# A new order of the small jobs in an attention loop: gate, cached values, gate in every head, and ScalarE's own transfers

## The chip, the cores and the metric

The kernel runs on all 8 cores of one Trainium2 chip, four cores on each of two dies. Every core runs the same program on its share of the rows. The metric is the device time of the slowest core in microseconds (us). A core has five engines with instruction queues of their own: PE (matrix multiplication, with its weight loads), DVE (elementwise work and reductions), ScalarE (ACT: activation functions and copies), POOL (GpSimd) and SP, which only issues transfers (DMA). They meet through semaphores alone. Transfers can be put into the queues of SP, POOL or ScalarE. Sums of products are built in eight PSUM banks.

## The reference

One layer of a streaming encoder for two groups of requests: 2048 new frames of one prompt, and 32 new frames of a running stream (the sample) with 2048 cached keys and values. In short:

```
h      = LayerNorm(x)
x_a, b, c, z_a, q, k, v, f, z_b, merge = split(h @ w_in)
y_a    = b * causal_conv3(c * x_a) * silu(z_a)
logits = q.k / 8 + cumsum(logsigmoid(f))[t] - cumsum(logsigmoid(f))[s],  masked to s <= t
y_b    = softmax(logits) @ v * silu(z_b)                # 8 heads of 64 columns
g_a, g_b = sigmoid(merge)                               # 1024 columns each
y      = LayerNorm(1.19 * h + (g_a * (y_a @ w_proj_a) + g_b * (y_b @ w_proj_b)) @ w_out)
```

All arithmetic is float32. The kernel gets that precision by splitting each operand into a high and a low part (`_hi`, `_lo`) of a type that PE multiplies fast, and by three matmuls for each product (the helper `three`, lines 668 to 670: high by high, high by low, low by high).

## The kernel before

Each core owns 16 query rows of every block of 128 prompt frames (256 rows, `OWN`) and 4 of the 32 sample frames. It first normalises all rows and computes keys and values of the whole prompt, then multiplies its own rows by the weight tiles of the other projections. A weight tile is 128 x 1024 floats (512 KB). SP loads it into a raw buffer (`load_w`), ScalarE rounds it to the high part (`split_w`, L1075), DVE subtracts to get the low part (`low_w`, L1358). Three slots hold split tiles, so a tile can be split when the tile three before it has been used.

The tiles have an order, the list `KINDS`. Its last 24 are not used ahead of attention but inside its loop, as work between the dependent steps: 16 gate tiles (`g`, 8 k-steps of three matmuls with 260 columns, in three parts of 3, 3 and 2 k-steps, one part to a unit) and 8 tiles of cached values of the sample (`cv`, two parts, one to a unit, each of two matmuls with 512 columns). Before, all gates come first (three units each, units 0 to 47) and then all cached values (two units each, units 48 to 63).

The loop has 64 units, 8 for each head. In unit u (head h = u // 8, step g = u % 8) PE does, in this order: the logits of two blocks of keys for the query rows that see them (L903, L904, ended by the mask matmul L906), a piece of a maximum (`max_piece`, L849), the part of a gate or of cached values, the weighted sum of values of unit u - 2 (`weigh`), and in some units a small transposition (`turn_neg`, L856). ScalarE computes exponents twice from the logits (L1232, L1235), evicts a finished gate (L1199), copies a finished head's output (`copy_o`, L1246), reads the transposed maxima (`read_neg`, L1171) and splits a weight. DVE reads the maximum (`read_max`, L1510 or L1507), subtracts for the low part of the exponents (`low_p`, L1613), splits the weight's low part, and for pairs of heads inverts the sums (`invert_sums`, L1619) and multiplies them in (`heads_out`, L1626 to L1630). All engines walk through the units in the program's order.

The maximum is a bound for the softmax: six pieces for each head, taken two heads ahead, in steps 5, 6, 7 and 0, 1, 2 of the loop (`MAX_AT`); for head 1 in units 0 and 1. One bank serves all pieces, so PE's next piece waits until DVE has read the one before. In step 3 (`NEG_AT`) the negated maxima of the next head are transposed by PE, read by ScalarE into `neg_rows` and brought into two rows of `q_main` by two transfers of 1 KB on POOL's queue (`load_q_rows`, L1822). The first logits of that head wait for them. POOL also copies keys (`copy_k`) and carries the heads' sums (`store_sums`, `spread_sums`).

Which tile is split in which unit is the table `SPLIT_AT`: one unit after the slot came free. SP's queue follows the same table: once a raw buffer has been split, it loads the next tile into it. A gate is evicted one unit after its last part (`EVICT_AT`), and two banks take turns for gates.

Behind the loop come the tail of the sample (`sample_heads`, `fold_sample`, `sample_gate`), the projections of both mixers with the gates (`proj_half`), the output matmuls and the last LayerNorm. SP stores y_prompt in four pieces, and the sample's rows ahead of the last two of them (L657, L661).

## Time and profile before

| | |
|---|---|
| median of 3 runs | 530.32 us (529.46 to 532.17) |
| the profiled execution | 534.42 us |
| its span, slowest core (core 6) | 532.6 us |
| spans of the 8 cores | 521.4 to 532.6 us |
| PE busy | 503.5 us, 95% of the span |
| DVE busy | 350.7 us, 66% |
| ScalarE busy | 217.5 us, 41% |
| POOL busy | 118.9 us, 22% |

The span runs from the first to the last instruction of the slowest core; the execution's own time holds 1.8 us more. Keys, values and the projections ahead of attention take the first 320 us, the loop goes from there to about 464 us, projections and outputs follow until 518 us, and the rest is the last normalisation and the stores. A busy PE is not a PE at full speed: the clock that it is granted has two levels, and matmuls at the lower one count as busy too.

### The profile page before, as it was taken

What the parts mean: (1) busy time and instruction counts of PE and PEld (TensorE: products, weight loads), DVE (VectorE), ACT (ScalarE), POOL (GpSimd) and SP (SyncE); (2) the same over time, 40 slices, a digit from 0 to 9 for tenths busy, and PEclk for the clock granted to TensorE, in tenths of its full rate; (3) what the DMA queues carried; (4) which work ended last, traced back from release to release, by engine and by line L of the source; (5) the groups of instructions that cost most, each with busy time, mean ns of one, the idle gap of its engine ahead of it and who ended that gap; (6) DMA issues with size and microseconds to landing.
All of it is one profiled execution on the core that took longest, in us unless ns stands there. A gap on an engine that the chain in (4) does not pass through costs nothing. (4 is left out here: it accounts for less than half of the span.)

```text
span 532.6 us, 10287 instructions; the slowest of 8 cores (521.4 to 532.6 us)
## 1 busy us (share of the span) xinstructions
PE 503.5 (95%) x4043; PEld 482.6 (91%) x4043; DVE 350.7 (66%) x684; ACT 217.5 (41%) x441; POOL 118.9 (22%) x202
## 2 busy tenths in 40 slices
PE   6998999999999999989999998999999997999981
PEld 2998999999999999989998998999999975899981
DVE  5895656465665744147798876666886875879644
ACT  4632213133322233144555554556465564666200
POOL 1041322222221413057810200121133131000103
PEclk9999999999999999989999997999999997899995
DMA  7849595959687574999999976448866898456002
GB/s 222 299 65 155 158 101 156 151 175 189 135 133 123 104 99 77 161 230 261 249 303 256 339 214 162 126 133 237 223 181 188 241 195 265 156 205 198 1 2 80
DMA packets 51596, 92.53 MB, mean 174 GB/s; under 512 B 8174, under 2 KB 34246, under 8 KB 50524
## 3 DMA queue, kind: packets, MB, share of 16 engines
q1 hardware_dynamic: 49372, 89.28, 70.0%
q0 software_dynamic: 2176, 2.60, 2.2%
q8 instruction: 32, 0.52, 0.5%
q14 instruction: 16, 0.13, 0.1%
HBM read 70.34 MB, written 19.72 MB: 169 GB/s over the span
## 5 line engine op out<-in xcount | busy, mean ns | idle before, releaser
L668 PE MATMUL bank<-sb_own_h_hi,sb_w_hi 128*128 128x260 f32 (+1 forms) x320 | 94.7, 296 | 0.0
L1358 DVE TENSOR_TENSOR sb_w_lo<-sb_w_raw,sb_w_hi 128x1024 fp32r<-128x1024 f32 x64 | 78.1, 1221 | 23.9 <-ACT sb_w_hi L1075 23.8
L669 PE MATMUL bank<-sb_own_h_lo,sb_w_hi 128*128 128x260 f32 (+1 forms) x320 | 93.1, 291 | 0.0
L670 PE MATMUL bank<-sb_own_h_hi,sb_w_lo 128*128 128x260 f32 (+1 forms) x320 | 93.1, 291 | 0.0
L668 PE MATMUL bank<-sb_wv_hi,sb_h_hi 128*128 128x256 f32 (+3 forms) x272 | 79.6, 293 | 2.4 <-DVE sb_h_lo L1365 2.4
L670 PE MATMUL bank<-sb_wv_hi,sb_h_lo 128*128 128x256 f32 (+3 forms) x272 | 77.9, 286 | 0.0
L669 PE MATMUL bank<-sb_wv_lo,sb_h_hi 128*128 128x256 f32 (+3 forms) x272 | 77.6, 285 | 0.0
L1075 ACT ACTIVATE sb_w_hi<-sb_w_raw 128x1024 fp32r<-128x1024 f32 x64 | 67.8, 1059 | 21.2 <-PE bank L670 15.9
L668 PE MATMUL bank<-sb_h_hi,sb_wk_hi 128*128 128x256 f32 (+1 forms) x256 | 73.0, 285 | 1.8 <-DVE sb_h_lo L1365 1.8
L669 PE MATMUL bank<-sb_h_lo,sb_wk_hi 128*128 128x256 f32 (+1 forms) x256 | 73.7, 288 | 0.0
L670 PE MATMUL bank<-sb_h_hi,sb_wk_lo 128*128 128x256 f32 (+1 forms) x256 | 73.3, 286 | 0.0
L669 PEld LDWEIGHTS bank<-sb_own_h_lo,sb_w_hi 128*128 128x128 f32 x320 | 61.9, 193 | 1.8
L668 PEld LDWEIGHTS bank<-sb_own_h_hi,sb_w_hi 128*128 128x128 f32 x320 | 62.2, 194 | 0.4 <-DVE sb_w_lo L1358 0.2
L670 PEld LDWEIGHTS bank<-sb_own_h_hi,sb_w_lo 128*128 128x128 f32 x320 | 61.9, 193 | 0.0
L668 PEld LDWEIGHTS bank<-sb_wv_hi,sb_h_hi 128*128 128x128 f32 (+1 forms) x272 | 51.0, 188 | 3.2 <-DVE sb_h_lo L1365 2.8
L668 PEld LDWEIGHTS bank<-sb_h_hi,sb_wk_hi 128*128 128x128 f32 x256 | 49.4, 193 | 2.0 <-DVE sb_h_lo L1365 2.0
L669 PEld LDWEIGHTS bank<-sb_wv_lo,sb_h_hi 128*128 128x128 f32 (+1 forms) x272 | 51.1, 188 | 0.2
L670 PEld LDWEIGHTS bank<-sb_wv_hi,sb_h_lo 128*128 128x128 f32 (+1 forms) x272 | 51.0, 187 | 0.2
L1107 ACT ACTIVATE sb_v_own<-bank 32x256 f32<-32x256 f32 x34 | 12.8, 376 | 90.9 <-DMA d_values_lo<-sb_v_stage_lo 58.6
L669 PEld LDWEIGHTS bank<-sb_h_lo,sb_wk_hi 128*128 128x128 f32 x256 | 49.1, 192 | 0.0
L670 PEld LDWEIGHTS bank<-sb_h_hi,sb_wk_lo 128*128 128x128 f32 x256 | 48.8, 191 | 0.0
L1232 ACT ACTIVATE sb_probs_hi<-bank 128x512 fp32r<-128x512 f32 (+3 forms) x64 | 26.3, 411 | 50.9 <-PE bank L906 50.1
(268 smaller groups left out, 1181.3 us busy)
## 6 DMA issues: line engine op xcount, KB each, us to landing
sb_w_raw<-w_tiles SPq DMA_DIRECT2D x67, 512.0 KB, 8.3
sb_x<-x SPq DMA_DIRECT2D x16, 512.0 KB, 7.5
d_values_hi<-sb_v_stage_hi SPq DMA_DIRECT2D x8, 528.0 KB, 8.8
d_values_lo<-sb_v_stage_lo SPq DMA_DIRECT2D x8, 528.0 KB, 13.0
sb_values_hi<-d_values_hi SPq DMA_DIRECT2D x8, 528.0 KB, 7.4
sb_values_lo<-d_values_lo SPq DMA_DIRECT2D x8, 528.0 KB, 8.9
sb_k_main<-d_keys_hi SPq DMA_DIRECT2D x8, 512.0 KB
sb_k_cross<-d_keys_lo SPq DMA_DIRECT2D x8, 512.0 KB, 8.5
```

The source lines that it names most:

```text
L668: pe.matmul(out, w[0], x[0], start=first, stop=False)
L669: pe.matmul(out, w[0], x[1], start=False, stop=False)
L670: return pe.matmul(out, w[1], x[0], start=False, stop=last)
L1075: act.activation(to, of[:, :, :], ACT.Copy).then_inc(w_hi, 1)
L1107: act.activation(vown[t % 2][o, half * ATT // 2:(half + 1) * ATT // 2], of[o], ACT.Copy)
L1232: act.activation(high, logit, ACT.Exp).then_inc(p_hi, 1)
L1358: dve.tensor_tensor(lo, raw_of(n)[0][:, :, :], hi.bitcast(F32), ALU.subtract).then_inc(w_lo, 1)
```

## The change

The order of the small jobs in the loop changes, together with the tables that hang on it. Every head gets a gate in steps 0 to 2, cached values in steps 3 and 4, and a gate in steps 5 to 7. Splits move to steps 4, 7 and 1. Gates have one bank, which is evicted in the unit of the last part; the other bank sums the cached values through all heads. The maxima of head 1 move one unit later. The pair's sums are inverted in step 3 and multiplied in in step 4, and in odd heads ScalarE copies the output in step 5. ScalarE itself issues the transfers of the q rows and of the sample's output rows. The new values are loaded ahead of the loop. The sample's heads are formed at the loop's end, and half of the first projection comes between the last weights. In the last normalisation ScalarE adds the epsilon while it copies the variance, and POOL multiplies the gain in earlier.

```diff
...
-            ("c", 3), ("b", 3)] + [("g", i) for i in range(2 * KT)] + [("cv", i) for i in range(NB // 2)])
+            ("c", 3), ("b", 3)] + [x for h in range(H) for x in (("g", 2 * h), ("cv", h), ("g", 2 * h + 1))])
...
-MAX_AT = {0: [(1, 4)], 1: [(1, 5)]}
+MAX_AT = {1: [(1, 4)], 2: [(1, 5)]}
...
-NEG_AT = {2: 1} | {NG * (h - 1) + 3: h for h in range(2, H)}
+NEG_AT = {3: 1} | {NG * (h - 1) + 3: h for h in range(2, H)}
...
-    return {"g": 3 * j + 2, "cv": 3 * 2 * KT + 2 * j + 1}.get(kind, -1)
+    return {"g": NG * (j // 2) + (7 if j % 2 else 2), "cv": NG * j + 4}.get(kind, -1)
...
-SPLIT_AT = {u: [m for m in range(N_PRE + 2, N_IN) if last_unit(m - RING) + 1 == u] for u in range(UNITS + 2)}
-for _i, _u in enumerate((59, 60, 61, 62, 64)):
-    SPLIT_AT[_u].append(N_IN + _i)
+SPLIT_AT = {u: [] for u in range(UNITS + 2)}
+for _m in range(N_PRE + 2, N_IN):
+    SPLIT_AT[NG * ((_m - N_PRE) // 3 - 1) + (4, 7, 9)[(_m - N_PRE) % 3]].append(_m)
+for _i in range(RING + 2):
+    SPLIT_AT[60 + _i].append(N_IN + _i)
...
-EVICT_AT = {last_unit(m) + 1: m for m in range(N_PRE, N_IN) if KINDS[m][0] == "g"}
+EVICT_AT = {last_unit(m): m for m in range(N_PRE, N_IN) if KINDS[m][0] == "g"}
...
-    g_bank, cv_bank = bank[1:3], bank[1]
+    g_bank, cv_bank = bank[2], bank[1]
...
-        return g_bank[j % 2] if kind == "g" else in_bank[OWN_TILES.index(m) % 3]
+        return g_bank if kind == "g" else in_bank[OWN_TILES.index(m) % 3]
...
+                  23: lambda: load_v(0), 26: lambda: load_new_values(), 28: lambda: load_km(2)}
...
-            if u == NG:
-                load_new_values()
...
-            if n:
-                sp.wait_ge(s_out, 1)
-                sp.dma_start(y_sample, y_row[:, :]).then_inc(y_out, 16)
...
-                    pe.wait_ge(*((g_done, j - 1) if j >= 2 else released(OWN_TILES[OWN_TILES.index(N_PRE) - 3])))
+                    pe.wait_ge(*((g_done, j) if j else released(OWN_TILES[OWN_TILES.index(N_PRE) - 3])))
...
-            if m == N_PRE + 2 * KT and b == 0:
+            if j == 0 and b == 0:
                 pe.wait_ge(vnew_in, 32)
                 pe.wait_ge(pT_lo, 2)
-                pe.wait_ge(g_done, 2 * KT - 1)
...
+        def proj_half(i, x, ks=(0, QT)):
...
             s = SLOT_OF[m]
-            if x == 0:
+            if ks[0]:
+                pass
+            elif x == 0:
...
-            for k in range(QT):
+            for k in range(*ks):
...
+            if u == UNITS:
+                fold_sample()
+            if u == UNITS + 1:
+                proj_half(0, 0, (0, 2))
+            if u >= 2:
+                weigh(u - 2)
+            if u in NEG_AT:
+                turn_neg(NEG_AT[u])
+
...
         spread_last_sums(H - 2)
-        proj_half(0, 0)
+        proj_half(0, 0, (2, QT))
         spread_last_sums(H - 1)
-        fold_sample()
         proj_half(1, 0)
         proj_half(2, 0)
...
             if h >= 2:
                 act.wait_ge(q_rows[h % 2], 32 * (h // 2))
             act.activation(neg_rows[h % 2][:, :], neg_bank[0:4, 0:P], ACT.Copy).then_inc(neg_read, 1)
+            if h == 0:
+                act.wait_ge(qm_ones, 1)
+            act.wait_ge(neg_read, h + 1)
+            for i in range(2):
+                act.dma_start(qm[HD + 2 + i:HD + 3 + i, h, :].bitcast(F32).rearrange("a (t q) -> a t q", q=P),
+                              neg_rows[h % 2][2 * i:2 * i + 2, :].bitcast(F32)).then_inc(q_rows[h % 2], 16)
...
-            if h and g == (4 if h % 2 else 2):
+            if h and g == (5 if h % 2 else 2):
                 copy_o(h - 1)
...
-        act.activation(s_var[:, :], mean_bank[:, 2 * SOWN:3 * SOWN], ACT.Copy).then_inc(s_read, 1)
+        act.activation(s_var[:, :], mean_bank[:, 2 * SOWN:3 * SOWN], ACT.Copy, bias=EPS).then_inc(s_read, 1)
         act.wait_ge(s_turned, 1)
         act.activation(y_row[:, :], row_bank[0:KT * SOWN, 0:P], ACT.Copy).then_inc(s_out, 1)
+        act.wait_ge(s_out, 1)
+        act.dma_start(y_sample, y_row[:, :]).then_inc(y_out, 16)
...
+        def sample_heads():
+            dve.wait_ge(tile_done, KINDS.index(("cv", NB // 2 - 1)) + 1)
+            dve.wait_ge(late_in, 32)
+            dve.wait_ge(s_step, 3)
+            dve.scalar_tensor_tensor(out=hcols[:, :], in0=cv_bank[0:2 * SROWS, :], scalar=s_rcp, in1=hcols[:, :],
+                                     op0=ALU.mult, op1=ALU.mult).then_inc(osm_done, 1)
...
-            if g == 1 and h >= 3 and h % 2:
+            if g == 3 and h >= 3 and h % 2:
                 invert_sums((h - 3) // 2)
-            if g == 2 and h >= 3 and h % 2:
+            if g == 4 and h >= 3 and h % 2:
                 heads_out((h - 3) // 2)
             if g == 0 and h >= 4 and h % 2 == 0:
                 low_yb((h - 4) // 2)
...
+            if u == UNITS - 2:
+                sample_heads()
+            if u == UNITS + 1:
+                sample_gate()
...
         copy_k(0)
-        load_q_rows(0)
         copy_k(1)
-        load_q_rows(1)
         for h in range(H):
             if h + 2 < H:
                 copy_k(h + 2)
-                if h % 2:
-                    store_sums(h)
-                load_q_rows(h + 2)
-                if h % 2 == 0:
-                    store_sums(h)
+                store_sums(h)
                 spread_sums(h)
...
+        pool.wait_ge(late_in, 32)
+        gain_c, shift_c = (ln_cols[:, i, :].unsqueeze(2).broadcast_to([P, KT, SOWN]) for i in range(2))
+        pool.wait_ge(s_calc, 2)
+        pool.tensor_tensor(y_cen[:, :, :], y_cen[:, :, :], gain_c, ALU.mult).then_inc(s_calc, 1)
         pool.wait_ge(s_read, 2)
-        pool.tensor_scalar(s_var[:, :], s_var[:, :], EPS, None, ALU.add).then_inc(s_calc, 1)
-        pool.wait_ge(s_calc, 3)
         pool.tensor_tensor(s_rstd[:, :], s_var[:, :], power[:, :].broadcast_to([P, SOWN]), ALU.pow).then_inc(s_calc, 1)
         pool.wait_ge(s_calc, 4)
         pool.tensor_tensor(y_cen[:, :, :], y_cen[:, :, :], per_token(s_rstd), ALU.mult).then_inc(s_calc, 1)
-        pool.wait_ge(late_in, 32)
-        gain_c, shift_c = (ln_cols[:, i, :].unsqueeze(2).broadcast_to([P, KT, SOWN]) for i in range(2))
         pool.wait_ge(s_calc, 5)
-        pool.tensor_tensor(y_cen[:, :, :], y_cen[:, :, :], gain_c, ALU.mult).then_inc(s_calc, 1)
-        pool.wait_ge(s_calc, 6)
         pool.tensor_tensor(y_cen[:, :, :], y_cen[:, :, :], shift_c, ALU.add).then_inc(s_calc, 1)
...
```

## Rows read from the trace of the kernel before

**Rows 1.** The page's head, PE's busy time and the weight split of DVE.
```profile
span 532.6 us, 10287 instructions; the slowest of 8 cores (521.4 to 532.6 us)
...
PE 503.5 (95%) x4043; PEld 482.6 (91%) x4043; DVE 350.7 (66%) x684; ACT 217.5 (41%) x441; POOL 118.9 (22%) x202
...
L1358 DVE TENSOR_TENSOR sb_w_lo<-sb_w_raw,sb_w_hi 128x1024 fp32r<-128x1024 f32 x64 | 78.1, 1221 | 23.9 <-ACT sb_w_hi L1075 23.8
```
**Rows 2.** Waits of PE, 285 to 470 us: for whom, us in total, times, longest.
```profile
PE bank L903 <- DMA sb_q_main<-sb_neg_rows: 3.8, 1, 3.8
PE bank L849 <- DVE sb_piece_max L1510: 2.0, 2, 1.4
PE bank L668 <- DVE sb_probs_lo L1613: 0.7, 1, 0.7
```
**Rows 3.** Windows: stretch, length, busy us by engine, PEclk, share of DMA, GB/s.
```profile
48.80:50.70 1.90, 0.09 (x2) 0.08 (x1) 1.90 (x5) 1.85 (x5) 0.00 (x0) 1.00 0.45 154
50.90:54.30 3.40, 3.40 (x18) 3.40 (x18) 3.26 (x6) 0.41 (x2) 2.02 (x3) 0.51 0.75 110
...
446.90:457.10 10.20, 10.20 (x51) 8.49 (x50) 7.96 (x11) 6.54 (x11) 0.21 (x1) 0.50 0.50 158
```
**Rows 4.** Timeline of PE, units 12 to 14 and 52: start, length, instruction.
```profile
350.63 0.20 PE L906 MATMUL bank<-sb_masks_b 128*128 128x64 bf16 x1
...
352.76 0.20 PE L906 MATMUL bank<-sb_masks_b 128*128 128x64 bf16 x1
...
353.12 0.28 PE L668 MATMUL bank<-sb_own_h_hi,sb_w_hi 128*128 128x260 f32 x1
...
354.08 0.28 PE L670 MATMUL bank<-sb_own_h_hi,sb_w_lo 128*128 128x260 f32 x1
...
355.04 0.20 PE L906 MATMUL bank<-sb_masks_b 128*128 128x64 bf16 x1
355.08 0.48 PE L849 MATMUL bank<-sb_k_main,sb_q_main 66*128 66x512 f32 x1
...
437.28 0.20 PE L906 MATMUL bank<-sb_masks_b 128*128 128x64 bf16 x1
...
438.72 0.20 PE L906 MATMUL bank<-sb_masks_b 128*128 128x64 bf16 x1
```
**Rows 5.** Timeline of DVE, end of the maximum's read in unit 13.
```profile
354.80 0.14 DVE L1510 DVE_READ_ACCUMULATOR2_ANT sb_piece_max<- 128x1 f32 x1
```
**Rows 6.** The chain that ended last: start, length, what.
```profile
438.15 7.79 DMA sb_q_main<-sb_neg_rows
```
**Rows 7.** Timeline of SP's issues at the end.
```profile
526.17 0.33 SPq L657 DMA_DIRECT2D y_sample<-sb_y_sample_rows  x1
526.54 0.90 SPq L661 DMA_DIRECT2D y_prompt<-sb_y  x2
```
**Rows 8.** Timeline of DVE at the end.
```profile
523.57 1.40 DVE L1768 SCALAR_TENSOR_TENSOR sb_y<-sb_y,sb_small,sb_out_shift 128x512 f32<-128x512 f32 x2
```
**Rows 9.** Timeline of POOL at the end; in brackets its idle time before and the releaser.
```profile
521.77 0.65 POOL L1934 TENSOR_SCALAR sb_sample_var<-sb_sample_var 128x4 f32<-128x4 f32 x1 [1.27 <-ACT sb_sample_var L1299]
```
**Rows 10.** Timeline of ScalarE, from unit 11's end to unit 12's weight split.
```profile
350.43 0.27 ACT L1171 ACTIVATE sb_neg_rows<-bank 4x128 fp32r<-4x128 f32 x1 [0.75 <-PE bank L856]
350.87 0.39 ACT L1232 ACTIVATE sb_probs_hi<-bank 128x256 fp32r<-128x256 f32 x1 [0.18 <-PE bank L906]
...
351.41 0.40 ACT L1199 ACTIVATE sb_merge_gates<-bank 128x260 f32<-128x260 f32 x1
...
351.94 1.07 ACT L1075 ACTIVATE sb_w_hi<-sb_w_raw 128x1024 fp32r<-128x1024 f32 x1
```
**Rows 11.** The q rows' tile: count, ns min/median/max of POOL's issues, first and last start.
```profile
L1822 POOL DMA_DIRECT2D sb_q_main<-sb_neg_rows x16: 502/514/528, 303.4 to 438.1; - x16
```
**Rows 12.** Timeline of DVE: first of the pair's three products, and what follows.
```profile
420.00 0.42 DVE L1626 TENSOR_TENSOR sb_sum_rows<-sb_sum_rows,sb_silu_zb 128x256 f32<-128x256 f32 x1
...
421.35 0.49 DVE L1613 TENSOR_TENSOR sb_probs_lo<-sb_probs,sb_probs_hi 128x320 fp32r<-128x320 f32 x1
```

More of the change, by code:

```diff
@@ L922, in weigh @@
             last.then_inc(pv_done, 1)
-        for u in range(UNITS + 2):
-            h, g = divmod(u, NG)
-            if u < UNITS:
-                logits(u)
-                for what in MAX_AT.get(u, []):
-                    max_piece(*what)
-                for m, part in PARTS_AT[u]:
-                    if KINDS[m][0] == "g":
-                        in_tile(m, part)
-                    else:
-                        cache_values(m, part)
-            if u >= 2:
-                weigh(u - 2)
-            if u in NEG_AT:
-                turn_neg(NEG_AT[u])
-        def proj_half(i, x):
+        def proj_half(i, x, ks=(0, QT)):
             m = N_IN + i
             s = SLOT_OF[m]
-            if x == 0:
+            if ks[0]:
+                pass
+            elif x == 0:
                 pe.wait_ge(w_lo, W_KV + m + 1)
@@ L990, in spread_last_sums @@
                 last.then_inc(sums_spread, 1)
+        for u in range(UNITS + 2):
+            h, g = divmod(u, NG)
+            if u < UNITS:
+                logits(u)
+                for what in MAX_AT.get(u, []):
+                    max_piece(*what)
+                for m, part in PARTS_AT[u]:
+                    if KINDS[m][0] == "g":
+                        in_tile(m, part)
+                    else:
+                        cache_values(m, part)
+            if u == UNITS:
[6 more added lines that the diff above has]
+                turn_neg(NEG_AT[u])
         spread_last_sums(H - 2)
-        proj_half(0, 0)
+        proj_half(0, 0, (2, QT))
         spread_last_sums(H - 1)
-        fold_sample()
         proj_half(1, 0)
@@ L1050, in _ @@
         last.then_inc(s_moment, 1)
-        pe.wait_ge(s_calc, 7)
+        pe.wait_ge(s_calc, 6)
         pe.transpose(row_bank[0:KT * SOWN, 0:P], y_cen[:, :, :].rearrange("p i t -> p (i t)"), eye[:, :]).then_inc(s_turned, 1)
@@ L1635, in low_yb @@
                .then_inc(yb_lo, 1)
-        for u in range(UNITS + 2):
-            h, g = divmod(u, NG)
-            for what in MAX_AT.get(u, []):
-                read_max(*what)
-            if u < UNITS:
-                low_p(u)
-            for hh_, i in MAX_AT.get(u, []):
-                if i + 1 == NM:
-                    whole_max(hh_)
-            for m in SPLIT_AT.get(u, []):
-                low_w(W_KV + m)
-            if g == 1 and h >= 3 and h % 2:
-                invert_sums((h - 3) // 2)
-            if g == 2 and h >= 3 and h % 2:
-                heads_out((h - 3) // 2)
-            if g == 0 and h >= 4 and h % 2 == 0:
-                low_yb((h - 4) // 2)
         def sample_heads():
-            dve.wait_ge(tile_done, N_IN)
+            dve.wait_ge(tile_done, KINDS.index(("cv", NB // 2 - 1)) + 1)
             dve.wait_ge(late_in, 32)
@@ L1687, in low_sample @@
                .then_inc(ybs_lo, 1)
+        for u in range(UNITS + 2):
+            h, g = divmod(u, NG)
+            for what in MAX_AT.get(u, []):
+                read_max(*what)
+            if u < UNITS:
+                low_p(u)
+            for hh_, i in MAX_AT.get(u, []):
+                if i + 1 == NM:
+                    whole_max(hh_)
+            for m in SPLIT_AT.get(u, []):
+                low_w(W_KV + m)
+            if g == 3 and h >= 3 and h % 2:
+                invert_sums((h - 3) // 2)
+            if g == 4 and h >= 3 and h % 2:
+                heads_out((h - 3) // 2)
+            if g == 0 and h >= 4 and h % 2 == 0:
+                low_yb((h - 4) // 2)
+            if u == UNITS - 2:
+                sample_heads()
+            if u == UNITS + 1:
+                sample_gate()
         def merge(i):
@@ L1730, in _ @@
         gate_last(0)
-        sample_heads()
         gate_last(1)
-        sample_gate()
         last_heads()
@@ L1817, in load_forget @@
                 pool.dma_start(rows[:, PAST:SKEYS], ck_new_d[i]).then_inc(ck_s_in, 16)
-        def load_q_rows(h):
-            pool.wait_ge(neg_read, h + 1)
-            for i in range(2):
-                pool.dma_start(qm[HD + 2 + i:HD + 3 + i, h, :].bitcast(F32).rearrange("a (t q) -> a t q", q=P),
-                             neg_rows[h % 2][2 * i:2 * i + 2, :].bitcast(F32)).then_inc(q_rows[h % 2], 16)
         def copy_k(h):
```

1 line of the change is left out of this document (removed).

## The prediction, made before the changed kernel ran

> **What bounds the kernel now.** The page comes first: PE is busy for 95% of the span, and the cores lie between 521.4 and 532.6 us [rows 1]. The change leaves the kernel's matmuls as they are, so only time in which PE stands idle or runs slowly can be won or lost. The second view is the list of what PE waits for in the attention loop (285 to 470 us): one wait of 3.8 us for the q rows of the last head, two on a row maximum that DVE has not yet read (1.4 us at the start of the loop and 0.6 us at 433), one of 0.7 us on the last weights [rows 2]. The third is the windows: after the wait for the q rows the clock that PE was granted stands at its lower level (0.50, 1.2 GHz) for 10.2 us, so 5.1 us of work are lost there; after an idle stretch of 1.9 us much earlier it stood at 0.51 for 3.4 us [rows 3]. The fourth is the timeline of the three engines in one head, because a unit of the loop (8 to a head) has little to spare: PE issues the maximum of unit 14 at 355.08 [rows 4], and DVE ends its read of the previous one at 354.94 [rows 5]. The margin is 0.14 us.
>
> **What goes.**
> *The q rows.* Today units 52 to 55 hold only a part of the cached values and last 1.44 us or less [rows 4], and POOL's transfer lands 7.79 us after its issue [rows 6]. Afterwards unit 52 keeps its part (1.44), and units 53 to 55 hold gate parts, each some 0.8 us longer (three k-steps of three matmuls of 0.12 us, 353.12 to 354.08 in rows 4, against two wide ones). Logits 56 come about 2.4 us later, so of the 3.8 us about 0.8 stay if the landing takes as long: -3.0 (bounds -3.8 and -1.4).
> *The low clock behind it:* -5.1 (bounds -5.1 and 0).
> *The wait of 0.6 at 433:* there the maxima fall in longer units: -0.6. The wait of 1.4 at the loop's start only moves from unit 1 to unit 2: DVE now reads piece 4 of head 1 behind the split of unit 0, which waits for the first exponents either way. Taken as 0 (bounds -1.4 and +0.3).
> *The tail.* SP issues the last two stores of y_prompt at 526.54, behind its wait for the sample row (526.17) [rows 7]; the data were ready when DVE ended at 523.57 + 1.40 = 524.97 [rows 8]. With that store on ScalarE, SP can issue the last one at about 525.05 and not at 526.54 + 0.45: -1.9. The sample path itself loses at least the addition of 0.65 us at 521.77 [rows 9] and, the gain being multiplied in while POOL waits for the variance, ends before that; so it is not late next (bounds -2.3 and -1.3).
>
> **What is added.**
> *Maximum of unit 6.* Piece (h+2, 1) needs the read of piece 0, which DVE does in unit 5 behind everything of unit 4: split a weight, and in odd heads from 3 on the pair's three products. Today unit 12 (unit 4 of head 1) goes so, from its mask matmul at 350.63: ScalarE ends the q rows at +0.07, starts the exponents at +0.24, evicts a gate at +0.78, and starts the weight split at +1.31 [rows 10]; DVE's read of the maximum ends at +4.31 [rows 5], 3.00 after the split's start. PE comes for the next maximum at +4.45 [rows 4].
> Afterwards PE comes sooner: unit 4 with a cached part takes 1.44, unit 5 with three k-steps 2.28 [rows 4], so it asks at 1.44 + 2.28 + 0.04 = +3.76. ScalarE loses the eviction and the copy of o in this unit, but two transfers now stand in its queue ahead of the exponents. No row shows a transfer issued by ScalarE. The nearest are SP's (two one after the other take 0.90 us [rows 7]) and POOL's issue of these very rows, 0.51 each, 1.03 for two [rows 11]. I take 0.90: the exponents start at 0.07 + 0.07 + 0.90 = +1.04 (the second 0.07 for the wait on its own write), the split 0.54 later at +1.58, the read ends at +4.58, PE starts 0.05 after it: 0.87 us of waiting. In heads 3 and 5 DVE has the pair's products in between, 420.00 to 421.35 [rows 12]: 1.35 more, 2.22. The maxima exist for heads 0 to 5: 4 x 0.87 + 2 x 2.22 = +7.9. With 1.03 for the two issues it is +8.7; if they hold up nothing, the split starts at +0.78 and the waits are 0.07 and 1.42: +3.1.
> SP's pair at 526.54 shows the issuer busy for 0.45 us a transfer [rows 7]. The Trainium skill ("Perfetto Trace Analysis", section "DMA Instruction — HWDGE (DVE, Sync)") says that the sequencer is free for its next instruction only when the descriptors stand and that two sequencers share the one generator under a lock; by it the exponents do wait, and longer when SP issues at that moment. This speaks for the term as taken.
> *From unit 7 to unit 1 of the next head.* ScalarE now evicts the gate in the unit in which it ends, and the split stands behind. Counted from unit 7's mask, the gate part starts at +0.36 (352.76 to 353.12) and its six matmuls end at about +1.35 [rows 4], the eviction (0.27) moves the split to +1.65, the read of the next maximum ends at about +4.5 (3.00 less 0.14, this one has no accumulator read). PE asks at 1.92 + 2.28 + 0.04 = +4.24 (unit 7 has one k-step fewer than unit 13, so 2.28 - 0.36): 0.25 in six heads, +1.5 (bounds 0 and 3).
> *The end of the loop.* PE now waits in unit 64 for the sample's heads, which DVE computes behind three splits of 1.22 [rows 1] and the pair's 1.35, the first of which can start about 1.9 after unit 60's mask (0.24 + 0.54 + 1.07 of rows 10): 6.9 without the small passes between. PE needs 1.44 + 3 x 1.9 less what is no longer there, about 6.5 (estimate). I take a wait of 1.5 against 0.7 today: +0.8 (bounds -0.7 and +2). Half of the first projection, moved ahead of the last weights, fills none of it, for it stands behind this wait.
> *The clock.* Waits of over 2 us in heads 3 and 5 and of 1.5 at the end look like the idle 1.9 us behind which the clock stood low for 3.4 us [rows 3]: 1.7 us lost each. Taken twice, +3.4 (bounds 0 and +15, three times 10.2 us at half speed).
> At nothing I cost the first head's rows (read at 303.4 [rows 11], well ahead of the loop, where ScalarE has idle time) and the earlier load of the new values, which only fills SP's queue; without that cover each would cost about one pair of issues, 0.9. What ScalarE queues behind the transfers (exponents 4, then the split) is in the sum.
>
> **Sum.** -3.0 - 5.1 - 0.6 - 1.9 + 7.9 + 1.5 + 0.8 + 3.4 = +3.0 us. The profiled execution took 534.42 us (span 532.65, 1.8 around it), 4.1 more than the median of 530.32, and its own low clock may be part of that, in which case the median has less to win there. I round up: 530.3 + 3.3 = **533.6 us**.
>
> **Rivals.**
> *The transfers cost ScalarE nothing* (faster). Then the waits of unit 6 shrink from 7.9 to 3.1, the two long ones to 1.4, and the clock falls at one of them at most: 3.3 - 4.8 - 2.5 = -4.0, 526.3 us. It decides as soon as the exponents of unit 4 start at +0.24 as today. For it: the transfers are of 1 KB. Against it: SP's row does not shrink below 0.33 for a small one [rows 7]. The Trainium skill ("DMA: Bandwidth & Descriptors", section "Issuing engines are not separate DMA queues") holds the time to initiate a DMA to be usually small relative to the DMA itself; by it this is the case, as the transfer takes 7.79.
> *No new wait at all* (faster): DVE keeps ahead of PE everywhere, -3.0 - 5.1 - 0.6 - 1.9 = -10.6, 519.7 us. Against it stands the margin of 0.14 us.
> *The waits come, the clock holds* (no change): 3.3 - 3.4, 530.2 us. For it: the dense gate matmuls that now stand in every head.
> *The clock falls long* (slower): two low stretches of 10.2 us as behind the q rows and not of 3.4: 3.3 - 3.4 + 10.2 = +10, 540.4 us.
>
> **How the numbers follow.** A change under 0.5% (2.65 us) can't be told from none here: faster is below 527.7, slower above 533.0. Forecast 0.45, its own range 530 to 538, of this 0.30 slower and 0.15 within; free transfers 0.20 (0.18 faster, 0.02 within); no wait 0.08, faster; clock holds 0.17 (0.15 within, 0.02 slower); long low clock 0.10, slower. Together 0.26 faster, 0.32 within, 0.42 slower. The range reaches into the last case and, downward, past that of the free transfers: 523 to 540.5.
>
> **What would show it.** In the waits of PE the q rows fall to under 1.5 us, and waits on a row maximum appear six times in unit 6 (0.9, and 2.2 in heads 3 and 5) and six times in unit 1. ScalarE's exponents of unit 4 start about 0.8 us later than today after the mask. SP's last store is issued right after DVE's last pass, the span ends 1.9 us sooner after PE's last output tile. The prediction is wrong if ScalarE goes on at once after its transfers, if PE has no waits in unit 6, or if the low clock stays away from the loop.

## The result, and the profile after

The changed kernel takes 549.95 us (median, 549.39 to 551.64), the kernel before 530.95 beside it (529.46 to 532.17): a ratio of 1.0363, 95% interval 1.0332 to 1.0393. The forecast was 533.6 us, range 523 to 540.5. The direction was right, the size was not: +19.0 us and not +3.3. The profiled execution took 549.39 us; its cores lie between 535.3 and 547.6 us, 12 us apart. Ratios here and below leave out executions in which one die's cores lag at a lower clock or whose time lies over 1.5% above the kernel's fastest.

The page's head and the busy time of the engines, as [rows 1]:
```profile
span 547.6 us, 10287 instructions; the slowest of 8 cores (535.3 to 547.6 us)
...
PE 513.0 (94%) x4043; PEld 490.7 (90%) x4043; DVE 350.5 (64%) x684; ACT 218.0 (40%) x441; POOL 108.9 (20%) x185
```
PE's waits on the slowest core (core 2), 280 to 490 us, as [rows 2] (us in total, times, longest). The maximum is L845 now (L849 before), its read L1519 (L1510), the mask matmul that begins a unit's count L902 (L906):
```profile
PE bank L845 <- DVE sb_piece_max L1519: 11.0, 8, 2.5
PE bank L955 <- DVE sb_head_cols L1650: 1.8, 1, 1.8
PE bank L899 <- DVE sb_ya_b L1575: 0.4, 1, 0.4
```
The wait for the q rows of [rows 2] is gone on this core (two of the other seven wait 1.7 and 1.3 us), and the maximum is waited for in its place: 1.43 us in unit 2, 1.03 to 1.06 in unit 6 of heads 0, 1, 2 and 4, 2.47 and 2.38 in heads 3 and 5, and 0.6 ahead of the loop.

Windows of the same core, as [rows 3] (stretch, length, busy us by engine, PEclk, share of DMA, GB/s):
```profile
389.20:406.30 17.10, 17.10 (x88) 16.51 (x87) 9.43 (x16) 6.51 (x14) 3.05 (x4) 0.50 0.55 138
433.60:450.70 17.10, 17.10 (x89) 16.51 (x87) 9.56 (x16) 6.51 (x14) 2.98 (x4) 0.50 0.60 166
478.00:488.20 10.20, 10.20 (x40) 8.00 (x39) 4.08 (x9) 4.40 (x8) 0.00 (x0) 0.50 0.71 217
```
PE is busy for every microsecond of the first two, at 1.2 and not 2.4 GHz: 8.55 us of work lost in each. That is what the page's 94% hides.

PE's masks and maxima in units 20 to 22 (head 2) and 30 (head 3), as [rows 4]; in brackets the idle time before and its releaser:
```profile
363.59 0.20 PE L902 MATMUL bank<-sb_masks_b 128*128 128x64 bf16 x1
365.03 0.20 PE L902 MATMUL bank<-sb_masks_b 128*128 128x64 bf16 x1
...
367.30 0.21 PE L902 MATMUL bank<-sb_masks_b 128*128 128x64 bf16 x1
368.54 0.50 PE L845 MATMUL bank<-sb_k_main,sb_q_main 66*128 66x512 f32 x1 [1.03 <-DVE sb_piece_max L1519]
...
385.05 0.21 PE L902 MATMUL bank<-sb_masks_b 128*128 128x64 bf16 x1
387.72 0.50 PE L845 MATMUL bank<-sb_k_main,sb_q_main 66*128 66x512 f32 x1 [2.47 <-DVE sb_piece_max L1519]
```
ScalarE in unit 20, as [rows 10]:
```profile
363.39 0.27 ACT L1172 ACTIVATE sb_neg_rows<-bank 4x128 fp32r<-4x128 f32 x1 [0.40 <-PE bank L852]
363.69 1.17 ACTq L1177 DMA_DIRECT2D sb_q_main<-sb_neg_rows  x2
364.95 0.38 ACT L1239 ACTIVATE sb_probs_hi<-bank 128x256 fp32r<-128x256 f32 x1 [1.30 <-PE bank L667]
365.23 0.38 ACT L1242 ACTIVATE sb_probs<-bank 128x256 f32<-128x256 f32 x1
365.50 1.06 ACT L1076 ACTIVATE sb_w_hi<-sb_w_raw 128x1024 fp32r<-128x1024 f32 x1
```
DVE in units 28 to 30, as [rows 5, 12]:
```profile
384.37 1.23 DVE L1367 TENSOR_TENSOR sb_w_lo<-sb_w_raw,sb_w_hi 128x1024 fp32r<-128x1024 f32 x1 [0.52 <-ACT sb_w_hi L1076]
385.51 0.42 DVE L1635 TENSOR_TENSOR sb_sum_rows<-sb_sum_rows,sb_silu_zb 128x256 f32<-128x256 f32 x1
...
386.41 0.42 DVE L1639 TENSOR_TENSOR sb_o_pair<-sb_o_pair,sb_sum_rows 64x256 f32<-64x256 f32 x1
386.86 0.70 DVE L1519 CUSTOM_DVE_ANT_0 bank<-bank,sb_masks_b 128x512 f32<-128x512 f32 x1
```
The last three lists are the chain that was forecast, link by link. ScalarE issues two transfers for 1.17 us, starts the exponents 1.36 us after the mask (363.59) and not 0.24, so the split comes late, so DVE's subtraction, behind it in head 3 the pair's three products, and only then the read for which PE stands.

The chain that ended last holds the same steps for head 3 (start, length, what), where [rows 6] showed a transfer:
```profile
381.43 0.59 ACTq L1177
382.05 0.57 ACTq L1177
...
383.38 0.96 ACT sb_w_hi L1076
384.51 1.00 issue
...
386.86 0.70 DVE bank L1519
387.72 0.50 PE bank L845
```

The end of the program: SP's last stores, as [rows 7] (start, us), and the last instructions of the engines' queues at the program's closing line, of the kernel after and of the kernel before (ns min/median/max, start). The latter rows of the kernel before stand neither in its rows above nor in the prediction:
```profile
541.56 0.99 SPq L658 DMA_DIRECT2D y_prompt<-sb_y  x2
```
```profile
L1943 POOLq DRAIN  x1: 5108/5108/5108, 540.8 to 540.8; - x1
...
L1943 SPq COMPARE_BRANCH  x1: 38/38/38, 544.6 to 544.6; - x1
```
```profile
L1946 POOLq DRAIN  x1: 5848/5848/5848, 525.1 to 525.1; - x1
...
L1946 SPq COMPARE_BRANCH  x1: 38/38/38, 529.4 to 529.4; - x1
```
In both kernels POOL ends last: at 525.1 + 5.85 = 530.95 before, when SP's stores had landed by 529.4; at 540.8 + 5.11 = 545.9 after, SP at 544.6. From DVE's start on the last residual to the span's end it is 15.61 us before (seven of eight cores; DVE's passes of [rows 8] lie in it) and 13.31 after: 2.3 less, for another reason than forecast (experiments 9 and 11).

### The profile page after: what moved, and what is told of

The parts are those of the page before. It is cut to its first block and busy times, and to the rows that moved or that the text cites. A ratio compares the mean times of both kernels' runs of the same rounds, so it can differ in the third digit from the quotient of the medians.

```text
span 547.6 us, 10287 instructions; the slowest of 8 cores (535.3 to 547.6 us)
## 1 busy us (share of the span) xinstructions
PE 513.0 (94%) x4043; PEld 490.7 (90%) x4043; DVE 350.5 (64%) x684; ACT 218.0 (40%) x441; POOL 108.9 (20%) x185
## 5 line engine op out<-in xcount | busy, mean ns | idle before, releaser
L665 PE MATMUL bank<-sb_own_h_hi,sb_w_hi 128*128 128x260 f32 (+1 forms) x320 | 95.9, 300 | 0.7 <-DVE sb_w_lo L1367 0.7
L666 PE MATMUL bank<-sb_own_h_lo,sb_w_hi 128*128 128x260 f32 (+1 forms) x320 | 94.4, 295 | 0.0
L667 PE MATMUL bank<-sb_own_h_hi,sb_w_lo 128*128 128x260 f32 (+1 forms) x320 | 94.4, 295 | 0.0
L1367 DVE TENSOR_TENSOR sb_w_lo<-sb_w_raw,sb_w_hi 128x1024 fp32r<-128x1024 f32 x64 | 79.8, 1246 | 20.4 <-ACT sb_w_hi L1076 19.9
L666 PEld LDWEIGHTS bank<-sb_own_h_lo,sb_w_hi 128*128 128x128 f32 x320 | 63.3, 198 | 2.4
L665 PEld LDWEIGHTS bank<-sb_own_h_hi,sb_w_hi 128*128 128x128 f32 x320 | 63.5, 198 | 1.3 <-DVE sb_w_lo L1367 1.2
L667 PEld LDWEIGHTS bank<-sb_own_h_hi,sb_w_lo 128*128 128x128 f32 x320 | 63.3, 198 | 0.0
L1622 DVE TENSOR_TENSOR sb_probs_lo<-sb_probs,sb_probs_hi 128x512 fp32r<-128x512 f32 (+3 forms) x64 | 36.4, 570 | 24.9 <-ACT sb_probs L1242 24.8
```

The source lines that it names most:

```text
L665: pe.matmul(out, w[0], x[0], start=first, stop=False)
L666: pe.matmul(out, w[0], x[1], start=False, stop=False)
L667: return pe.matmul(out, w[1], x[0], start=False, stop=last)
L1367: dve.tensor_tensor(lo, raw_of(n)[0][:, :, :], hi.bitcast(F32), ALU.subtract).then_inc(w_lo, 1)
L1622: dve.tensor_tensor(pl[u % 3][:, 0:w], p32[u % 2][:, 0:w], ph[u % 3][:, 0:w].bitcast(F32), ALU.subtract)\
```

## The experiments

Two theories went in. W: the 2.4 us waits of heads 3 and 5 pull PE's clock down, and that, not the waiting, is most of the loss. G: the clock is low because every head now holds dense gate parts, whatever waits. Ratios are against the kernel before, run beside each; this differed from chip to chip (medians 530.95 to 535.46), so the expectations' microseconds are best read as ratios to 530.95.

### 1. e1_pair_back: the pair's products back in steps 1 and 2

```diff
-            if g == 3 and h >= 3 and h % 2:
+            if g == 1 and h >= 3 and h % 2:
                 invert_sums((h - 3) // 2)
-            if g == 4 and h >= 3 and h % 2:
+            if g == 2 and h >= 3 and h % 2:
                 heads_out((h - 3) // 2)
```


> The pair's inversion and three products go back to steps 1 and 2; all else stays as changed. Theory W (the 2.4 us waits of heads 3 and 5 pull the clock down): every wait of unit 6 is about 1.05 us, the low clock between 380 and 460 us is gone on all cores, and the time falls by 2 x 1.4 us of waiting and 2 x 8.55 us of half speed (17.1 us low each): 549.95 - 19.9 = 530.0 us. Rival G (the clock is low because every head now holds dense gate parts, whatever waits): the waits shrink the same way, the low stretches stay, 549.95 - 2.8 = 547.1 us.

Measured: 1.0085 (1.0051 to 1.0119), so 14.8 us of the 19 are gone. PE's waits on core 2, 326 to 455 us, and the granted clock of a longer stretch in after and here:
```profile
PE bank L845 <- DVE sb_piece_max L1519: 6.5, 6, 1.3
PE bank L852 <- DVE sb_neg_max L1532: 1.4, 2, 0.7
PE bank L845 <- DVE sb_piece_max L1516: 0.8, 1, 0.8
```
```profile
380.00:455.00 75.00, 69.28 (x621) 65.25 (x620) 54.19 (x105) 42.16 (x102) 11.77 (x20) 1.00 0.71 210
```
```profile
380.00:455.00 75.00, 69.08 (x477) 65.44 (x476) 45.59 (x84) 31.79 (x78) 10.29 (x12) 0.77 0.66 190
```
The second window is this kernel's core 2, the third after's. PE is as busy in both; it does 621 matmuls in one and 477 in the other. On six of the eight cores the clock stands at its upper level through the whole loop, with the same gate parts in it; on the two others it falls once, for 3.4 us behind a wait of 1.85 and for 6.8 behind one of 1.3. G falls, W stands. The time stayed 1% above the forecast of W for two new things: the inversion (1.75 us) now keeps the transposition of step 3 waiting twice (L852), and several cores wait 0.4 to 1.9 us for the first maxima of head 4 or for the q rows. Just behind the loop the clock still falls on six cores, for 3.4 to 10.2 us, although the wait for the sample's heads is 0.3 us here and not 1.8; what pulls it down there is not shown.

### 2. e2_read_first: the read of the maximum ahead of the split's subtraction

```diff
-            for m in SPLIT_AT.get(u, []):
+            for m in ([] if g == 4 and h < H - 1 else SPLIT_AT.get(u, [])):
                 low_w(W_KV + m)
+            if g == 5 and h < H - 1:
+                for m in SPLIT_AT.get(u - 1, []):
+                    low_w(W_KV + m)
```


> DVE's subtraction of the split of step 4 moves to step 5, behind the read of the maximum; the pair's products stay in step 4. By W: no wait in unit 6 of heads 0, 1, 2 and 4 (the read can then end about 2.6 us after unit 4's mask, PE comes at 3.76), about 0.97 us in heads 3 and 5 (exponents' subtraction ends 2.51 after the mask, three products 1.35, read 0.85, so 4.71 against 3.76), no low clock in the loop: 549.95 - 4 x 1.05 - 2 x 1.45 - 17.1 = 525.8 us. By G the low clock stays: 542.9 us. If the split's subtraction is not what the read stands behind, the waits stay near 1 us.

Measured: 1.008 (1.0037 to 1.0122). The waits of unit 6 go as expected: on core 7 one of 0.7, in head 3, is all that is left between 326 and 385 us. But PE, now ahead, waits 0.8 to 1.7 us in unit 1 of head 4 on seven cores (for the read L1516 of the step before) and up to 2.5 us for the q rows of head 7, and behind such waits the clock falls again for 3.4 to 10.2 us. The chain was right; the next one was not seen (experiments 5 and 6).

### 3. e4_q_pool: the q rows' transfers back on POOL

```diff
-            act.wait_ge(neg_read, h + 1)
-            for i in range(2):
-                act.dma_start(qm[HD + 2 + i:HD + 3 + i, h, :]...
...
+                load_q_rows(h + 2)
```


> The q rows' transfers go back to POOL's queue, all else stays as changed. If the two issues on ScalarE (1.17 us in the profile after) delay the chain, the exponents of unit 4 start 0.24 us after the mask and not 1.36, so the waits of unit 6 fall by 1.12 us: none in heads 0, 1, 2, 4 and 1.3 in heads 3 and 5. By W (1.05 us waits left the clock alone, 2.4 did not) the low clock is gone or shorter; a wait for the q rows of 0 to 0.8 us comes back: 549.95 - 4.2 - 2.3 - 17.1 + 1 = 527 us, 540 if 1.3 us are enough to pull the clock down half as long. If the issues cost nothing, waits and time stay as after, 550 us.

Measured: 1.0177 (1.0149 to 1.0205). The four waits of 1.03 are gone (one core has one of 0.72), and those of heads 3 and 5 are 1.32 us on most cores, where 1.3 was expected: the two issues do cost ScalarE 1.1 us on the path. But 1.32 us still pulled the clock down on five cores, on three of these for 17.1 us, and other waits came: 0.8 to 2.0 us for the maxima of unit 1 (L1510) on seven cores, and up to 2.1 us for the q rows where at most 0.8 was expected, some with the clock low behind them. So the time came out at the higher of the two numbers, 540 us (1.017).

### 4. e6_light_after: head 4 with cached values first

```diff
+LIGHT = 4
...
-            ("c", 3), ("b", 3)] + [x for h in range(H) for x in (("g", 2 * h), ("cv", h), ("g", 2 * h + 1))])
+            ("c", 3), ("b", 3)] + [x for h in range(H) for x in
+            ((("cv", h), ("g", 2 * h), ("g", 2 * h + 1)) if h == LIGHT else (("g", 2 * h), ("cv", h), ("g", 2 * h + 1)))])
...
+    if (kind, j) in (("cv", LIGHT), ("g", 2 * LIGHT)):
+        return NG * LIGHT + (1 if kind == "cv" else 4)
```


> The changed kernel with the jobs of head 4 alone in the order cached values, gate, gate, so that the wait of 2.4 us in unit 6 of head 3 is followed by two gate units and then by two units of cached values, while the wait of head 5 is followed by five gate units as before. Theory L (the low clock lasts until lighter units come): behind head 3's wait no core stays low longer than about 10 us, behind head 5's some still stay 17.1 us; the slowest cores gain up to 3.4 us, 546 to 550 us. Rival P (the length depends only on how long after the wait the clock fell): 17.1 us behind head 3's wait too, 550 us. By either the wait in unit 6 of head 4 grows from 1.03 to about 1.4 us, because the gate's eviction now stands ahead of the split there.

Measured: 1.0316 (1.0283 to 1.0349). Behind head 3's wait the clock was low for 3.4 us on five cores and for 17.1 us on three: theory L falls, lighter units do not end the low stretch. (The wait in unit 6 of head 4 became 0.58 and not 1.4 us on most cores; the reason is not shown.) What goes with its length is the moment of its fall. The 26 falls behind the 32 waits of 2.4 to 2.7 us in heads 3 and 5 of after and of experiment 12 (eight cores, two waits each):

| from PE's restart to the fall, us | low for, us | after | experiment 12 |
|---|---|---|---|
| -0.02 to 0.41 | 3.4 | 1 | 5 |
| 0.54 to 0.70 | 6.8 | 2 | 1 |
| 0.79 to 1.01 | 10.2 | 1 | 3 |
| 1.34 to 1.61 | 17.1 | 9 | 1 |
| -0.74 to -0.56 (before it) | 20.5 | 0 | 3 |

Six of the 32 waits left the clock alone. Of the twelve falls behind the same two waits in this experiment eleven fit the table's order, and one does not (0.69 us ahead of the restart, 17.1 us low). Waits of another length do not follow it: behind the 1.9 us of experiment 6 a fall at 0.22 or 0.43 us was 6.8 us long, one at 1.88 us only 3.4. The same wait at the same place costs a core nothing or 10 us, by a moment that no edit here sets; the metric takes the worst of eight cores.

### 5. e5_best: both orders, the sample's heads earlier, the loop's first maximum read earlier

```diff
+            if u == 0:
+                read_max(*MAX_AT[1][0])
-            for what in MAX_AT.get(u, []):
+            for what in (MAX_AT.get(u, []) if u != 1 else []):
                 read_max(*what)
+            if u == UNITS - 3:
+                sample_heads()
...
-            if u == UNITS - 2:
-                sample_heads()
```
with the edits of experiments 1 and 2.

> Both edits (pair back to steps 1 and 2, read of the maximum ahead of the subtraction), DVE forms the sample's heads in unit 61 ahead of its splits, and reads the first maximum of the loop ahead of the first subtraction. By W: no wait on a maximum anywhere in the loop, none for the sample's heads: 549.95 - 4.8 - 4.2 - 1.4 - 1.8 - 17.1 = 520.6 us, and 515.5 if the low clock at the loop's end goes too. By G: 549.95 - 12.2 = 537.8 us.

Measured: 0.9933 (0.9897 to 0.9968), faster than before, not as fast as forecast. No wait is left in unit 6 or for the sample's heads, but 0.5 to 2.0 us in unit 1 of heads 4 and 6. DVE and then POOL on core 5:
```profile
386.18 2.99 DVE L1367 TENSOR_TENSOR sb_w_lo<-sb_w_raw,sb_w_hi 128x1024 fp32r<-128x1024 f32 x1 [1.27 <-ACT sb_w_hi L1076]
389.09 0.68 DVE L1516 TENSOR_REDUCE sb_piece_max<-bank 128x1 f32<-128x512 f32 x1
```
```profile
386.17 1.91 POOL L1839 CAST sb_k_cross<-sb_k_main 64x2048 fp32r<-64x2048 f32 x1
```
The subtraction, 1.22 us by itself, takes 2.99 where POOL's copy of the keys began 0.01 ahead of it: 1.91 + 1.22 less 0.14, one after the other. The Trainium skill ("SBUF — State Buffer", section "SBUF: two separate sides") says that DVE and GpSimd share a pair of ports as an exclusive lock, which a DVE instruction with two SBUF inputs needs against a GpSimd instruction that reads SBUF: the first holds it for its whole length, and the other is blocked. This row agrees.

### 6. e7_copy_late: the copy of the keys later

```diff
-                pool.wait_ge(qk_done, NG * (h - 1))
+                pool.wait_ge(qk_done, NG * (h - 1) + 4)
             pool.tensor_copy(ks[h % 2][0:HD, :], km[h % 3][0:HD, :].bitcast(F32)).then_inc(k_copied, 1)
```


> e5_best with POOL's copy of the keys (1.9 us) held back until unit 3 of the head, instead of starting with the head. Theory: in e5_best the copy runs beside DVE's subtraction of a split, which then takes 2.99 us instead of 1.22 (core 5, 386.18), and that makes the waits of 0.5 to 2.0 us in unit 1 of heads 4 and 6 and the low clock behind them on cores 1, 5 and 6. Then no subtraction is above 1.3 us there, these waits and the low clock go, and the slowest cores gain 1.8 us of waiting and 3.4 to 5.1 us of half speed: from 0.993 to about 0.981 of before. Rival (the waits come from the weights' arrival or from the pair's products): they stay, 0.993.

Measured: 1.0004 (0.9976 to 1.0031), worse than experiment 5. In the loop no subtraction of a split is above 1.23 us on any core, and the waits of unit 1 are gone, as expected. In heads 3 and 5 the copy now meets the exponents' subtraction of step 2, late already by the inversion (1.74 us) and the split of step 1; it takes 1.52 us for 0.55, and the transposition behind it waits. DVE, and PE's waits, on core 5:
```profile
376.77 1.52 DVE L1622 TENSOR_TENSOR sb_probs_lo<-sb_probs,sb_probs_hi 128x384 fp32r<-128x384 f32 x1
```
```profile
PE bank L852 <- DVE sb_neg_max L1532: 4.5, 3, 1.9
```
Two waits of 1.9 instead of two of up to 2.0, and the clock low behind one of them on all eight cores.

### 7. e8_pair_spread: the pair's work in steps 3 and 5

```diff
-            if h and g == (5 if h % 2 else 2):
+            if h and g == (6 if h % 2 else 2):
                 copy_o(h - 1)
...
-            if g == 5 and h < H - 1:
-                for m in SPLIT_AT.get(u - 1, []):
+            wait_for = 2 if h >= 3 and h % 2 else 1
+            if g == 4 + wait_for and h < H - 1:
+                for m in SPLIT_AT.get(u - wait_for, []):
                     low_w(W_KV + m)
-            if g == 1 and h >= 3 and h % 2:
+            if g == (1 if h == H - 1 else 3) and h >= 3 and h % 2:
                 invert_sums((h - 3) // 2)
-            if g == 2 and h >= 3 and h % 2:
+            if g == (2 if h == H - 1 else 5) and h >= 3 and h % 2:
                 heads_out((h - 3) // 2)
```


> e7_copy_late with the pair's inversion in step 3 and its products in step 5, behind the read of the maximum (the split's subtraction then in step 6, the copy of o in step 6). Expected: the waits of 0.69 us of the transposed maximum in heads 3 and 5 (PE in unit 3, for DVE's inversion of 1.75 us in unit 1) go, 2 x 0.69, so about 0.978 of before. Rival: DVE has about 16 us of work in these heads against 16.7 us of PE's, and is late for one of the maxima instead: waits of up to 1 us in units 6 to 1 of heads 3 and 5, no gain over e7_copy_late or a loss with the clock.

Measured: 0.9931 (0.99 to 0.9961), against 1.0004 without it and 0.978 expected. The transposition's waits are gone (on one core 1.04 is left). DVE is not late; what is late now are transfers, the keys' on five cores (0.8 to 3.0 us) and the q rows' on seven (0.5 to 2.0). PE on core 4, and SP's issue of the keys:
```profile
399.26 0.50 PE L845 MATMUL bank<-sb_k_main,sb_q_main 66*128 66x512 f32 x1 [2.95 <-DMA sb_k_main<-d_forget_prompt]
```
```profile
388.34 0.45 SPq L595 DMA_DIRECT2D sb_k_main<-d_keys_hi  x1
```

### 8. e10_keys_first: the keys' loads ahead of the weight's

```diff
-            if g == 0 and h:
-                if h + 2 < H:
-                    load_km(h + 2)
-                if h + 1 < H:
-                    load_ks(h + 1)
...
+            if g == NG - 1:
+                if h + 3 < H:
+                    load_km(h + 3)
+                if h + 2 < H:
+                    load_ks(h + 2)
             for m in SPLIT_AT[u]:
```


> e8_pair_spread with SP's loads of the next keys issued in step 7 ahead of that step's weight load, and not at the next head's start behind it (core 4 of e8_pair_spread: the keys' logits of the old head ended at 384.3, the load was issued at 388.34, and PE waited 2.95 us for it at 396). Expected: the waits on a transfer of the keys in unit 5 of heads 2, 4 and 5 (0.7 to 3.0 us, on up to six cores) go with the low clock behind them: from 0.993 to about 0.986 of before. Rival (the transfers as a whole are the bound there): the keys land sooner and the weights or values as much later, waits of the same size move to other units, 0.993.

Measured: 0.9832 (0.9796 to 0.9867), the fastest of all, 1.7% under the kernel before and about 5% under the change. The page's head, the granted clock in the page's 40 slices, and all of PE's waits on the slowest core (core 0), 326 to 455 us:
```profile
span 522.1 us, 10287 instructions; the slowest of 8 cores (513.5 to 522.1 us)
...
PEclk9999899999999999999999999999999999989996
```
```profile
PE bank L852 <- DVE sb_neg_max L1532: 0.7, 1, 0.7
```
In the loop the clock stays at its upper level on all eight cores; just behind the loop it falls on two, for 3.4 us.

### 9. e9_before_q_act: the kernel before with the q rows on ScalarE

```diff
-                load_q_rows(h + 2)
...
+                act.dma_start(qm[HD + 2 + i:HD + 3 + i, h, :]...
```


> The kernel before with only the q rows' transfers moved to ScalarE. If the order of the jobs is what removed the 3.8 us wait for the q rows, that wait stays above 3 us here, with the low clock behind it, and the two issues (1.17 us) delay the weight split where it stands in unit 4 (units 12 and 36): waits of about 1 us on a maximum in two heads, +2 us, 1.004 of before. If ScalarE's queue brings the rows sooner, the wait falls under 1.5 us and the low clock goes: 0.985 of before.

Measured: 1.0028 (1.0001 to 1.0055). The expectation of over 3 us was wrong in its measure: the wait for the q rows is 0.85 to 1.8 us here, and in the kernel before it is 1.0 to 2.25 us on seven cores and 3.8 on core 6 alone. Two waits on a maximum came as expected (0.87 in head 1, 0.51 in head 4), and a third of 0.6. And the end is shorter, which was not expected: 14.29 us from the last residual, on seven of eight cores, and not 15.61, because POOL's last drain is:
```profile
L1940 POOLq DRAIN  x1: 4540/4540/4540, 524.6 to 524.6; - x1
```
4.54 and not 5.85 us, with 16 transfers fewer on POOL's queue.

### 10. e12_keys_first_q_pool: experiment 8 with the q rows on POOL

> e10_keys_first with the q rows' transfers back on POOL. Expected: where DVE reads the maximum ahead of the split, the 1.17 us that ScalarE spends on the two issues stand in nobody's way, so nothing is gained in the loop by taking them back; the end grows by 1.31 us (15.61 against 14.29 us from the last residual to the span's end, and POOL's last drain 5.85 against 4.54 us, in the kernel before and in e9_before_q_act), so 1.0025 times e10_keys_first. Rival: the issues still delay the exponents on PE's path and the time falls by 1 us or more.

Measured: 0.9848 (0.98 to 0.9895), not told apart from 0.9832; the end is 14.63 against 13.31 us on nearly all cores, POOL's drain 6.41 against 5.11. So in the good order ScalarE's transfers are worth the 1.3 us of that drain, and no more can be told from these intervals (with POOL, waits for the q rows of up to 2.5 us came back).

### 11. e11_before_tail: the kernel before with the edits of the last normalisation alone

> The kernel before with the edits of the last normalisation alone: the sample rows' store on ScalarE, the epsilon in ScalarE's copy, the gain multiplied in earlier. Expected by the prediction: the stretch from the last residual (DVE) to the span's end falls from 15.6 us by 1.9 (1.3 to 2.3), 0.9964 of before. Rival: the sample's path stays last and it falls by under 0.7 us, 0.999.

Measured: 0.9974 (0.9945 to 1.0004). The stretch falls by 0.98 us on six cores and not at all on two: neither the forecast nor the rival. POOL's last instructions end that much sooner, and its drain with them; SP's earlier store frees nothing, as SP was not last. With the 1.31 of experiment 9 this makes the 2.3 of the change.

### 12. e13_wait_back: the two waits put back into experiment 8

```diff
-            for m in ([] if g == 4 and h < H - 1 else SPLIT_AT.get(u, [])):
+            for m in ([] if g == 4 and h < H - 1 and h not in (3, 5) else SPLIT_AT.get(u, [])):
...
-            if g == (2 if h == H - 1 else 5) and h >= 3 and h % 2:
+            if g == (2 if h == H - 1 else 4) and h >= 3 and h % 2:
                 heads_out((h - 3) // 2)
```


> e10_keys_first with DVE's order of the change put back in unit 4 of heads 3 and 5 alone (exponents' subtraction, split's subtraction, three products, and only then the read of the maximum), to see the two waits by themselves. Theory W: two waits of about 2.4 us, low clock behind them on most cores, 3 to 17 us long, the slowest core with both long: 2 x 2.4 + 2 x 8.5 = 22 us, from 0.983 to about 1.024 of before; 1.007 if it stays at 3 to 7 us. Rival (the waits cost only themselves): 0.992.

Measured: 1.0044 (0.999 to 1.0099), 2.1 points or 11 us over experiment 8, of which the waits themselves are 4.9. So the waits cost more than themselves: the rival's 0.992 is passed, the 1.007 of short low stretches is nearest, and the 1.024 of two long ones was not reached. Over every execution the medians are 541.4 and 535.45 us, 1.011. Core 2 and core 4, same wait, head 5 of the one and head 3 of the other:
```profile
428.80:449.30 20.50, 19.76 (x97) 19.07 (x98) 9.46 (x22) 6.51 (x14) 1.03 (x2) 0.50 0.57 179
```
```profile
386.90:390.30 3.40, 3.34 (x17) 3.24 (x18) 1.18 (x5) 0.00 (x0) 0.53 (x2) 0.51 0.24 92
```

## Why the prediction was right in its chain and wrong in its size

The two profiled executions, slowest core against slowest core: 547.6 - 532.6 = +15.0 us of span, where the sum had +3.0.

| term | forecast | measured |
|---|---|---|
| waits of PE in the loop | -3.0 - 0.6 + 7.9 + 1.5 + 0.8 = +6.6 | 12.6 against 6.7 (6.5 in [rows 2], and 0.2 for DVE's `sb_ya_b`): +5.9 |
| the end | -1.9 | -2.3 |
| the clock | -5.1 + 3.4 = -1.7 | 44.4 us at half against 23.8: (44.4 - 23.8) / 2 = +10.3 |

**The step that failed is the clock term.** Of the three new places where it was to fall (heads 3 and 5, the loop's end) it took two stretches of 3.4 us, half of each lost, after the idle 1.9 us at 49 us of [rows 3]. Measured on the slowest core are 17.1, 17.1 and 10.2 us: 22.2 us lost and not 3.4, above even the bound of 15. (The 23.8 us of before hold 6.8 at 324.0 and 3.4 twice ahead of the loop, which the core shown of after happens not to have; that hides 6.8 us of the miss.) Experiments 1 and 12 show that the first two falls come from the waits of heads 3 and 5; for the third, at the loop's end, the wait is not shown to be the cause, as it fell there in experiment 1 too. The row chosen was the shortest of several: the same view had 6.8 us at 324.0 and 10.2 behind the q rows, both in the loop that the change touches, and the 10.2 were used for the gain and not for the loss. The rival with the long low clock was priced as two stretches of 10.2 and given a tenth. It should have been priced as the slowest of eight cores meets it: with two such waits on each, four of the eight cores had both stretches 17.1 us long.

**What was taken from one core.** Core 6's wait of 3.8 us for the q rows and the clock behind it were counted as a gain of 8.1 us; the other seven cores of before waited 1.0 to 2.25 us. The clock behind it was less of an accident: it fell behind this wait on five of the eight cores, for 6.8 to 10.2 us. Another core ends last from run to run, so what one core alone waits for is not the kernel's gain.

**The waits.** In unit 6 they were forecast as 0.87 and 2.22 and are 1.03 to 1.06 and 2.38 to 2.47. The missing 0.16 to 0.25 are ScalarE's issues: 1.17 us for two, and not the 0.90 of SP. That ScalarE goes on only behind its issues was the step that the rival of free transfers denied, and it holds (the row of 363.69, experiment 3). The Trainium skill ("Perfetto Trace Analysis", section "DMA Instruction — HWDGE (DVE, Sync)") has the sequencer free for its next instruction only after the descriptors are generated, and this row agrees. The Trainium skill's rule that the time to initiate a transfer is usually small beside the transfer ("DMA: Bandwidth & Descriptors", "Issuing engines are not separate DMA queues") is true here in the ratio: on core 1, where PE waited for the q rows, it went on 8.45 us after the first issue (438.83 to 447.28), and the two issues are 1.17 us of that. It would mislead all the same: the 1.17 us stood on the path in six heads of every core, and the landing held PE up on two cores alone. From unit 7 to unit 1 a wait of 0.25 was forecast six times; the idle time there is below 0.1 us each, but for 0.2 and 1.2 us once on cores 1 and 7. The wait at the loop's start stayed as said (1.43), that for the sample's heads is 1.8 (forecast 1.5).

**The end.** The sum was near (-1.9, -2.3) and the reason wrong: the prediction followed SP's stores and did not look at what POOL's queue does after its last instruction, which was 1.5 us later.

**The rest.** The three terms leave 15.0 - 5.9 + 2.3 - 10.3 = 1.1 us unassigned, of which 0.6 are the wait ahead of the loop. The other 4 us between +15.0 and the +19.0 of the medians are the distances of the profiled executions from their medians: before's is 3.5 us above (534.42 to 530.95), after's 0.6 below (549.39 to 549.95). The prediction suspected that the median has less to win, and rounded up by 0.3 for it; it was 3.5.

## What to carry to other kernels

A wait on the engine that bounds the kernel is to be priced with what its clock does behind it: here two waits, 4.9 us together, came with up to 41 us at half speed, 20.5 us of work lost (core 2 of experiment 12), and a margin of 0.14 us in the trace of before was the warning. Take that price from the row nearest in place, at the slowest of the cores that can meet it, and take gains from what all cores share. Then look for what was waiting its turn: each wait removed here uncovered the next (the split's subtraction, POOL's copy beside DVE, the inversion, the order of SP's loads). With some of them gone the new order of jobs was level with the old or 0.7% faster (experiments 5 to 7), with all of these gone 1.7% faster.

## What the chip showed that was not expected

PE stayed at the lower clock for 17.1 us while it was busy all the time (20.5 in three cases, in one of them busy for 19.76), and behind the waits of 2.4 us how long went with the moment of the fall. Waits of about 1.03 us, four on most cores of after, never pulled it down; of the eight of 1.43 us at the loop's start there one did, of 14 of 1.32 us in experiment 3 five, of 32 of 2.4 us and more 26. The length of a single wait is no rule, though: on cores 0 and 4 of the kernel before four waits of 0.7 to 1.2 us within 17 us (from 437.6 on) came ahead of 10.2 and 13.7 us at the lower clock. What sets the moment of the fall no run here shows, and no edit here moved it on purpose; that stays open.

The length of POOL's last drain goes with the transfers that it issued: 16 fewer make it 1.31 us shorter in the kernel before and 1.30 in experiment 8's order, 0.08 us each, and it is the last thing that the program waits for. It goes with when it begins as well (5.85 us before, 6.41 on most cores of experiment 11, both with 67 transfers), so the surer measure is from the end of POOL's last computation to the span's end: 7.26 us with 67 transfers and 5.95 with 51, in both kernels and in experiments 8 to 11.

A subtraction on DVE took 2.99 us beside a copy on POOL and 1.22 without, and a smaller one 1.52 instead of 0.55: the one engine's instruction waited for the end of the other's.
